# The fourth expert's up matrix is issued one wait earlier

**Trace summary.** One profiled execution on the slowest core, in us unless ns is written; L12 is line 12 of the kernel. 1 busy time (PEld: TensorE's weight loads), 2 busy tenths in 40 slices (PEclk: granted clock), 3 DMA queues, 4 the chain that ended last, 5 costly groups with the idle time before them and its releaser, 6 DMA issues.

```text
span 1222.9 us, 24151 instructions
## 1 busy us (share of the span) xinstructions
PE 1021.1 (83%) x9499; PEld 563.2 (46%) x9499; DVE 400.6 (33%) x1149; ACT 239.9 (20%) x507; POOL 191.4 (16%) x389
## 2 busy tenths in 40 slices
PE   2899998899789889695689999999978998957564
PEld 1444447654455445352345555545445555524331
DVE  0320115835522212121443435543652222201115
ACT  0401003621421112121231111110232112101102
POOL 0320000200132212121110001002013222202111
PEclk9999999999799989898889999989979999978887
DMA  9998232977689999999883235337754969999984
GB/s 343 348 305 299 89 127 95 365 306 286 247 295 384 382 398 391 410 392 397 300 322 137 70 128 183 138 138 275 296 242 159 353 222 376 393 414 400 395 321 153
DMA packets 79350, 344.62 MB, mean 282 GB/s; under 512 B 8883, under 2 KB 9011, under 8 KB 66996
## 3 DMA queue, kind: packets, MB, share of 16 engines
q1 hardware_dynamic: 57828, 291.40, 62.0%
q0 software_dynamic: 14512, 41.78, 10.4%
q10 hardware_dynamic: 6944, 10.49, 2.5%
HBM read 320.02 MB, written 23.63 MB: 281 GB/s over the span
## 4 chain that ended last, share of the span: by engine, by line
PE 64%; DMA 18%; DVE 10%; ACT 3%; issue 2%; SPq 2%; POOL 0%; ACTq 0%; POOLq 0%; DVEq 0%
PE bank L908 14%; DMA arena<-in_moe_w_up_dram 12%; PE bank L698 12%; PE bank L973 10%; PE bank L915 8%; PE bank L827 7%; DMA ring<-in_ada_w_dram 5%; PE bank L608 4%; PE bank L1076 1%; PE bank L1052 1%; ACT arena L1363 1%; DVE arena L1485 1%; SPq L1518 1%; DVE arena L1483 1%; PE bank L680 1%
## 5 line engine op out<-in xcount | busy, mean ns | idle before, releaser
L908 PE MATMUL bank<-arena 128*32 128x256 f32 x2752 | 172.0, 406 | 55.7 <-DMA arena<-in_moe_w_up_dram 55.6
L908 PEld LDWEIGHTS bank<-arena 128*32 128x32 f32 x2752 | 93.3, 117 | 128.0 <-issue 78.0
L698 PE MATMUL bank<-ring,arena 128*128 128x512 f32 x336 | 146.7, 598 | 1.8 <-ACT arena L1111 1.8
L1483 DVE TENSOR_TENSOR arena<-arena,bank 128x64 f32<-128x64 f32 x136 | 27.5, 202 | 312.9 <-ACT arena L1363 312.9
L973 PE MATMUL bank<-arena,ring 128*128 128x384 f32 x384 | 127.1, 494 | 1.9 <-issue 1.9
L698 PEld LDWEIGHTS bank<-ring,arena 128*128 128x128 f32 x336 | 64.1, 192 | 82.3 <-issue 80.3
L908 PE MATMUL bank<-ring,arena 128*32 128x256 f32 x1536 | 91.7, 386 | 10.9 <-DMA ring<-in_moe_w_up_dram 7.9
L973 PEld LDWEIGHTS bank<-arena,ring 128*128 128x128 f32 x384 | 73.9, 193 | 54.8 <-issue 5.8
L915 PE MATMUL bank<-ring,arena 128*32 128x256 f32 x1248 | 75.4, 382 | 22.9 <-DVE arena L1485 20.5
L827 PE MATMUL bank<-ring,arena 128*128 128x512 f32 x192 | 83.2, 593 | 1.3 <-DVE arena L2048 1.3
L541 POOL DMA_DIRECT2D arena<-slot_rows x140 | 71.0, 508 | 60.7 <-POOL arena L551 43.5
(11 more groups left out here) (363 smaller groups left out, 1086.5 us busy)
## 6 DMA issues: line engine op xcount, KB each, us to landing
ring<-in_ada_w_dram SPq DMA_DIRECT2D x24, 2048.0 KB, 14.2
ring<-in_moe_w_down_dram SPq DMA_DIRECT2D x22, 2048.0 KB, 26.5
ring<-in_moe_w_gate_dram SPq DMA_DIRECT2D x16, 2048.0 KB, 27.4
ring<-in_moe_w_up_dram SPq DMA_DIRECT2D x16, 2048.0 KB, 32.9
arena<-in_moe_w_gate_dram SPq DMA_DIRECT2D x16, 2048.0 KB, 27.9
arena<-in_moe_w_up_dram SPq DMA_DIRECT2D x16, 2048.0 KB, 33.3
arena<-in_moe_w_down_dram SPq DMA_DIRECT2D x10, 2048.0 KB, 27.9
ring<-in_ev_w_in_dram SPq DMA_DIRECT2D x7, 2048.0 KB, 19.9
```

The costliest lines, as they stand in the source:

```text
L698: last = pe.matmul(bank[3 * (c % 2) + t], hT[:, k, t * P:(t + 1) * P], slot8(n)[:, k, :], start=k == 0, stop=k == KT - 1)
L908: last = pe.matmul(bank[1][q * BLK:(q + 1) * BLK, 0:HALF], slot_inT[:, k, :], both[:, :, k, q * P:(q + 1) * P], start=k == 0, stop=k == KT ...
L1483: dve.tensor_tensor(act_rows[:, two, :], silu_g[:, two, :], up, ALU.mult).then_inc(S["gated"], 1)
```

**Old kernel.**

| what | value |
| --- | --- |
| runs | 1221.16, 1209.24, 1219.16 us |
| median | 1219.16 us |
| span of the profiled execution | 1222.9 us (its own time is not listed apart from the runs) |
| TensorE matmuls busy | 1021.1 us, 83% |
| VectorE busy | 400.6 us, 33% |
| ScalarE busy | 239.9 us, 20% |
| chain that ended last: TensorE | 64% |
| chain that ended last: transfers | 18% |
| of it up matrices into the arena | 12% |
| read from HBM | 320.02 MB |

**Task.**

```python
_, eidx = lax.top_k(jnp.where(emask, sel, -jnp.inf), TOP_K)
wsel = jnp.take_along_axis(scores, eidx, axis=-1)
...
comb = jnp.sum(jax.nn.one_hot(eidx, N_EXPERTS, dtype=jnp.float32) * wsel[..., None], axis=1)
hg = jnp.einsum('td,edf->tef', t, w_gate)
hu = jnp.einsum('td,edf->tef', t, w_up)
act = jax.nn.silu(hg) * hu * comb[:, :, None].astype(t.dtype)
return jnp.einsum('tef,efd->td', act, w_down).reshape(B, L, D)
```

**Change tried.** SyncE no longer waits for the reading of the first rows (the semaphore `row_in0` of the layer) ahead of the issue of the fourth expert's up matrix. The three waits ahead of it stay: the table of blocks is ready, all six scatters have landed, and TensorE has picked the rows of blocks 0 and 1. The loop is run once for each of the two layers.

```diff
                 sp.wait_ge(table_rdy, layer + 1)
                 sp.wait_ge(scattered, 16 * 6 * (layer + 1))
                 sp.wait_ge(pick_mm, layer + 1)
-                sp.wait_ge(MS[layer]["row_in0"], 32)
                 expert_matrix(sp, layer, 3, first + 9, 1)
                 expert_through(layer, 0, 2)
                 expert_matrix(sp, layer, 3, first + 9, 2)
```

**Forecast.** Weight loads bound the first layer's expert stage and TensorE paces the second; -3 us and +1.5 us sum to -1.5 us of 1219.16, so 1217.7 us, between 1207 and 1225 (within 1%: 0.88).

**Outcome.** About level: a run takes 0.47% more time than it did.

The kernel became slower by about half a per cent: 1222.21 us (median of 13 runs, 1215.84 to 1227.73) against 1215.33 us (13 runs, 1209.20 to 1222.37). The ratio is 1.0047, 95% interval 1.0027 to 1.0066, so +5.7 us (+3.3 to +8.0, the ratio less one times 1215.33 us).

A forecast was written before the change was run, and what follows sets the result against it.

The forecast's parts named there:

- That the transfers of the first layer start earlier and gain 3 us: First layer's expert stage, bound by weight loads: removing the 4.5 us wait before the fourth up matrix gains an estimated 3 us.
- That queued weights hide the rows' delay in the first layer: First layer: TensorE's transposes of block 2 come about 3.3 us later, but the queued weights hide that.
- That the rows come about 3.3 us later: Both layers: with 2 MB of weights ahead, rows land after 6.7 us, not 3.36 us, delaying block 2's transposes about 3.3 us.
- That in the second layer TensorE loses only a part of it, 1.5 us: Second layer: the earlier up matrix gains nothing; TensorE, which sets the pace, loses 1.5 us of the 3.3 us.
- The way to the other side, 1229 us: Both layers' rows held up 5 us until 2 MB are through, first layer's loads gain nothing: about 1229 us.

**Why the prediction was wrong.**

The prediction put 3 us of gain in the first layer against 1.5 us of loss in the second, -1.5 us in all; measured were +5.7 us. That 1222.21 us still lies between the stated 1207 and 1225 us is due to the width of the range, and to a start at 1219.16 us, the median of three runs, where 13 runs have 1215.33 us.

The main cause: in the second layer the 2 MB of weights, issued half a us ahead of the reading of block 2's rows, make these rows land 8 us after their issue and not 2 us, TensorE stands still for them, and nothing behind makes up for it. With the wait taken out in the second layer alone the kernel took 9.5 us more (+6.0 to +13.0); with it taken out in the first layer alone it took 4.1 us less (-7.3 to -1.0). Their sum, +5.4 us, agrees with the measured +5.7 us.

- **That the transfers of the first layer start earlier and gain 3 us.** Right in the direction and by the traces, its size not settled by the timed runs. The up matrix no longer waits 4.5 us for the rows to land, the two stretches of 3.5 us behind the scatter that had moved 96 and 143 GB/s move 300 and 386, and the stretch from the first row read to the last queued load is 243.1 us and not 245.8 us, 2.7 us less. In the four profiled executions that kept the wait in the first layer this stretch is 243.8 to 245.8 us, in the two that had it taken out 241.6 and 243.1 us. The timed gain of the first layer alone, 4.1 us, holds the estimate in its interval (1.0 to 7.3); but the kernel that issued the matrix just behind the issue of the reading, in both layers, had as short a stretch (241.7 us) and no loss in the second layer, and was only 0.7 us faster (-2.9 to +1.5).
- **That queued weights hide the rows' delay in the first layer.** Right, although the delay was far larger than forecast. With the change in the first layer alone TensorE waited 8.3 us for the rows, 7.5 us more than before, but 16.6 us and not 25.0 us for queued up matrices.
- **That the rows come about 3.3 us later.** Mis-sized. In the first layer they took 8.69 us and not 3.36 us to land, in the second 7.91 us against 2.10 us where the wait was kept there: 5.3 and 5.8 us later. The prediction had taken the new landing to be 6.7 us, the median of all reads of rows in that stage; but that median is over reads in many situations, and this read stood directly behind a matrix of 2 MB, which itself took 9.2 us to land in the second layer. The median of that group hardly changed (7.0 us), while this one read, which counts, became slower by 5 us.
- **That in the second layer TensorE loses only a part of it, 1.5 us.** This is the step that failed. There was no slack to take up the rest: in the kernel that kept the wait in the second layer and left it out in the first, TensorE already stood 1.74 us for these rows. The profiled execution of the kernel before didn't show this; there the rows were copied at 926.04 us and TensorE came to them at 927.72 us. Two things made that slack. TensorE was itself held up in its first block: the gate and up matmuls lasted from 916.10 to 921.5 us, 5.4 us with two stops of 0.35 us in it, against 3.66 us in the profiled executions of the kernel after and of both halves of the change. And the rows were read sooner, 5.1 us after the last scatter was issued (917.24 to 922.38 us), against 6.7 us in the six other profiled executions. Why that execution differed, and how many are like it, isn't shown. The term was 6.9 us by the profiles (6.0 us of waiting, 0.9 us of slower matmuls behind it), not 1.5; the 9.5 us of the timed runs hold this in their interval (6.0 to 13.0), and the 2.6 us between the two aren't accounted for.
- **The way to the other side, 1229 us.** Half right: it named the holding up of the rows until the 2 MB are through, 5 us, and that came true in both layers (5.3 and 5.8 us); but it also had the first layer lose its gain, and with the wait taken out there alone the kernel was faster.

That the rows' lateness comes from the order is shown by the kernel in which the up matrix was issued behind the issue of the reading, not behind its landing: the rows landed after 2.04 us in the second layer, TensorE waited 1.7 us, and the time was that of before (ratio 0.9994, 0.9976 to 1.0012). In that same execution a read of 64 KB issued 0.2 us behind the matrix landed after 7.3 us, one issued 0.3 us ahead of it after 2.5 us. With half the matrix ahead TensorE waited 4.7 us, with all of it 7.7 us.

**What to carry to other kernels.**

A wait ahead of a large load may be there to let a small read through first: before it is taken out, look at who reads behind the load, and whether that reader has slack. The same edit can gain in one stage and lose in another: where loads are queued to the end of the stage, as in the first layer, an earlier start is worth at most the idle transfer time that it fills, and the reader's delay is hidden; where the next load waits for the compute anyway, as in the second, the earlier start is worth nothing and the delay counts in full. Price a read that will stand behind one large transfer by that transfer's own landing, not by the median of its group (8.05 us behind 2 MB that landed after 9.3 us, 4.99 us behind 1 MB that landed after 5.1 us). And slack read from one execution can be that execution's accident: TensorE's wait of 1.7 us for the rows, which two traces with the rows ahead of the matrix show, was absent from the one that the prediction had.

**What the runs showed of the hardware.**

The reading of block 2's rows (two transfers of 64 KB), begun by GpSimd 0.5 us after SyncE had issued 2 MB, landed after 8.05 us, together with these 2 MB (9.3 us after their issue); begun 1.4 us ahead of them it landed after 2.04 us. With the 2 MB in four transfers (576 packets on SyncE's queue for the same 2.10 MB, not 144), of which two were issued ahead of its first half and three ahead of its second, it landed after 6.19 us. The Trainium skill, "DMA: Bandwidth & Descriptors", section "Queues, rings and completion order", states that each transfer engine takes turns between the queues that have work, packet by packet. The runs here don't decide how far that goes: with packets of a quarter of the size the landing fell by 1.9 us, not to a quarter, and a part of that can be due to the quarters that were issued behind the reading.

The longer wait also cost clock. The windows of the kernel with the early matrix in the second layer alone (us; busy us and count of TensorE, its weight loads, VectorE, ScalarE, GpSimd; granted clock; share of the transfer engines; GB/s):

```profile
916.31:918.06 1.75, 1.75 (x32) 1.07 (x36) 0.61 (x3) 0.00 (x0) 0.00 (x0) 1.00 0.25 94
919.20:929.40 10.20, 2.50 (x48) 1.27 (x41) 0.82 (x4) 0.28 (x1) 2.83 (x6) 0.77 0.71 244
929.40:933.40 4.00, 4.00 (x36) 2.05 (x40) 0.42 (x1) 0.00 (x0) 2.29 (x5) 0.50 0.15 35
929.40:938.50 9.10, 8.75 (x104) 4.48 (x104) 1.16 (x4) 1.94 (x3) 3.05 (x8) 0.70 0.17 44
```

TensorE was busy 2.50 of 10.20 us, and in the 9.10 us after, in which it was nearly always busy, it was granted 0.70 of its full clock on average, 0.50 in the first 4.00 us of them. The 32 matmuls of L915 took 3.64 us there, at the lower of the clock's two levels, 1.2 and 2.4 GHz; in the block before the wait, at a granted clock of 1.00, they took 1.93 us. The shorter wait of 1.74 us, where the wait on the rows is kept, was followed by a lower clock too: TensorE was granted 0.77 from 913.69 to 921.06 us, and the 32 matmuls took 2.72 us. So the longer wait cost 0.9 us more at these matmuls, not the whole 1.7 us.
